# HGRN levels on the later half of each query block, gathered into one PSUM bank

### Which function is being tuned?

```python
S_t = diag(f_t) S_{t-1} + (1 - f_t) i_t^T          # state per head
o_t = S_t^T q_t
# the same, inside one chunk:
b = cumsum(log f)                                   # per key feature
decay = exp(b_t - b_s) if s <= t else 0
a[t, s] = sum_d q[t, d] * k[s, d] * decay[t, s, d]
o = a @ v
```

### What was edited?

For the levels 1 to 7 TensorE now moves only the 64 of 128 query columns that lie in the later halves of the blocks, so that the eight results of a round fill one bank of 512 columns, and one masked copy with matching strided views takes them over in place of two. The last round also writes one bank and is taken with one copy. The scaling of the queries now leaves out the earlier halves in every level round (before, in rounds 1, 2 and 3 of the first group and round 1 of the second, it went over both). Round 0 is as before.

```diff
--- before.py
+++ after.py
@@ -1217,14 +1217,23 @@
                     hh = 4 * s["grp"] + h
                     qv = qk[i % 2][:, 0, h, :]
                     kv_ = kh[:, hh, :] if r < 2 else qk[i % 2][:, 1, h, :]
-                    b = banks[h // 2]
-                    o = (h % 2) * 256
-                    if r <= LEVELS:
+                    if r == 0:
+                        o = (h % 2) * 256
                         for tt in range(2):
-                            last = nc.tensor.matmul(b[:, o + tt * P:o + (tt + 1) * P], kv_[:, tt * P:(tt + 1) * P],
-                                                    qv[:, tt * P:(tt + 1) * P], start=True, stop=True)
+                            last = nc.tensor.matmul(banks[h // 2][:, o + tt * P:o + (tt + 1) * P],
+                                                    kv_[:, tt * P:(tt + 1) * P], qv[:, tt * P:(tt + 1) * P],
+                                                    start=True, stop=True)
+                    elif r <= LEVELS:
+                        half = 1 << (r - 1)
+                        for tt in range(2):
+                            o = (2 * h + tt) * (P // 2)
+                            later = qv[:, tt * P:(tt + 1) * P].rearrange("p (b two c) -> p b two c", two=2, c=half)
+                            last = nc.tensor.matmul(banks[0][:, o:o + P // 2].rearrange("p (b c) -> p b c", c=half),
+                                                    kv_[:, tt * P:(tt + 1) * P], later[:, :, 1, :],
+                                                    start=True, stop=True)
                     else:
-                        last = nc.tensor.matmul(b[:, o:o + P], kv_[:, 0:P], qv[:, P:2 * P], start=True, stop=True)
+                        last = nc.tensor.matmul(banks[0][:, h * P:(h + 1) * P], kv_[:, 0:P], qv[:, P:2 * P],
+                                                start=True, stop=True)
                 last.then_inc(hg_scored, 1)
 
             def hvalues(s):
@@ -1809,7 +1818,7 @@
                     chain(vec.memset(decB[:, :, :], 1.0))
                     return
                 half, Fv, Bv, qv, kv_, qd, _kd = half_views(i)
-                lo = 0 if i < 4 or r == 1 else half
+                lo = half
                 vec.scalar_tensor_tensor(qd[:, :, lo:2 * half], qv[:, :, lo:2 * half], sc, Fv[:, :, lo:2 * half],
                                          ALU.mult, ALU.mult).then_inc(hg_qk, 1)
                 if r > LEVELS:
@@ -1837,15 +1846,19 @@
                     dve.wait_ge(hg_taken, i)
                 dve.wait_ge(hg_scored, i + 1)
                 banks = hg_banks[i % 2]
-                for j in range(2):
-                    if r <= LEVELS:
-                        m = hmask[:, r - 1:r, :] if r else ident[:, :].bitcast(U32).rearrange("p (a n) -> p a n", a=1)
-                        m = m.broadcast_to([P, 4, P])
+                if r == 0:
+                    m = ident[:, :].bitcast(U32).rearrange("p (a n) -> p a n", a=1).broadcast_to([P, 4, P])
+                    for j in range(2):
                         ins = vec.copy_predicated(probs[:, j, :].rearrange("p (a n) -> p a n", n=P), m,
                                                   banks[j][:, :].rearrange("p (a n) -> p a n", n=P))
-                    else:
-                        ins = vec.tensor_copy(probs[:, 2, 2 * j * P:(2 * j + 2) * P].rearrange("p (a n) -> p a n", n=P),
-                                              banks[j][:, :].rearrange("p (a n) -> p a n", n=2 * P)[:, :, 0:P])
+                elif r <= LEVELS:
+                    half = 1 << (r - 1)
+                    into = probs[:, 0:2, :].rearrange("p j (a b two c) -> p (j a) b two c", b=P // (2 * half), two=2, c=half)
+                    m = hmask[:, r - 1, :].rearrange("p (b two c) -> p b two c", two=2, c=half)[:, :, 1, :]
+                    ins = vec.copy_predicated(into[:, :, :, 1, :], m.unsqueeze(1).broadcast_to([P, 8, P // (2 * half), half]),
+                                              banks[0][:, :].rearrange("p (a b c) -> p a b c", a=8, c=half))
+                else:
+                    ins = vec.tensor_copy(probs[:, 2, :], banks[0][:, :])
                 ins.then_inc(hg_taken, 1)
 
             do = {"setup": setup, "lin": linear, "rt": rt_, "bc": bc, "cosr": cosr, "gain": gain, "shift": shift,
```

### What did one profiled run look like?

How to read it: one execution, slowest core, us unless ns; L and a number is a source line. 1 busy time by engine, 2 the same in 40 slices (tenths; PEclk the granted TensorE clock), 3 DMA queues, 4 the chain that set the end, 5 groups by cost and what they waited for, 6 DMA issues and landing times.

```text
span 1375.2 us, 22727 instructions
## 1 busy us (share of the span) xinstructions
PE 1237.3 (90%) x8638; PEld 1111.0 (81%) x8638; DVE 803.5 (58%) x1578; ACT 601.7 (44%) x1085; POOL 53.5 (4%) x51
## 2 busy tenths in 40 slices
PE   4999998988977898999998989999999879998886
PEld 4998897988977897988897988788767669887666
DVE  4765544658846865565666334655666464675563
ACT  4864346352221243433343334554555335563442
POOL 0000000001112000000000000000000000001000
PEclk9999999999978999999999988999999879889998
DMA  6454443442322452477874751211111114322100
GB/s 241 153 170 152 148 147 106 153 138 80 122 65 74 138 189 77 128 265 281 288 270 168 269 202 62 77 62 64 60 46 62 47 58 142 108 77 77 62 32 31
DMA packets 48396, 175.03 MB, mean 127 GB/s; under 512 B 5376, under 2 KB 6016, under 8 KB 47776
## 3 DMA queue, kind: packets, MB, share of 16 engines
q1 hardware_dynamic: 47664, 169.77, 36.7%
q0 software_dynamic: 624, 3.80, 0.8%
HBM read 172.50 MB, written 1.05 MB: 126 GB/s over the span
## 4 chain that ended last, share of the span: by engine, by line
PE 38%; issue 10%; DVE 6%; ACT 2%; POOL 0%; ACTq 0%; DVEq 0%; POOLq 0%
PE lin L1078 9%; PE lin L1080 8%; PE lin L1079 8%; PE score L1179 2%; PE o_bank L1201 2%; PE sum_bank L1142 2%; PE lin L1093 1%; PE lin L1094 1%; PE lin L1095 1%; PE score L1111 1%; DVE probs L1648 1%; PE sum_bank L1155 1%; PE pt_bank L1189 0%; DVE probs L1680 0%; DVE rstd L1615 0%
## 5 line engine op out<-in xcount | busy, mean ns | idle before, releaser
L1502 DVE TENSOR_TENSOR w_lo<-w_raw,w_hi 128x1024 fp32r<-128x1024 f32 (+1 forms) x272 | 328.6, 1214 | 239.9 <-ACT w_hi L1311 194.2
L1311 ACT CAST w_hi<-w_raw 128x1024 fp32r<-128x1024 f32 (+1 forms) x272 | 275.3, 1035 | 106.0 <-PE lin L1080 73.8
L1078 PE MATMUL lin<-XH,w_hi 128*128 128x256 f32 x448 | 130.8, 292 | 3.1 <-DVE w_lo L1502 3.1
L1080 PE MATMUL lin<-XH,w_lo 128*128 128x256 f32 x448 | 128.8, 287 | 0.0
L1079 PE MATMUL lin<-XL,w_hi 128*128 128x256 f32 x448 | 128.7, 287 | 0.0
L1078 PE MATMUL lin<-NH,w_hi 128*128 128x256 f32 x416 | 120.4, 290 | 1.4 <-DVE NL L1628 1.4
L1079 PE MATMUL lin<-NL,w_hi 128*128 128x256 f32 x416 | 117.6, 283 | 0.0
L1080 PE MATMUL lin<-NH,w_lo 128*128 128x256 f32 x416 | 117.6, 283 | 0.0
L1437 ACT ACTIVATE probs<-score,stat 128x512 f32<-128x512 f32 (+1 forms) x88 | 52.9, 606 | 112.3 <-DVE stat L1742 85.4
L1078 PEld LDWEIGHTS lin<-XH,w_hi 128*128 128x128 f32 x448 | 87.7, 196 | 6.1 <-issue 6.1
L1078 PEld LDWEIGHTS lin<-NH,w_hi 128*128 128x128 f32 x416 | 79.6, 191 | 14.5 <-issue 12.6
(11 more groups left out here) (343 smaller groups left out, 3166.3 us busy)
## 6 DMA issues: line engine op xcount, KB each, us to landing
w_raw<-in_ada SPq DMA_DIRECT2D x48, 512.0 KB, 5.7
w_raw<-in_w_out SPq DMA_DIRECT2D x32, 512.0 KB, 3.3
w_raw<-in_gate SPq DMA_DIRECT2D x22, 512.0 KB, 6.6
w_raw<-in_up SPq DMA_DIRECT2D x22, 512.0 KB, 3.6
w_raw<-in_ffn_out SPq DMA_DIRECT2D x16, 512.0 KB, 3.9
w_raw<-in_q SPq DMA_DIRECT2D x16, 512.0 KB, 3.5
w_raw<-in_z SPq DMA_DIRECT2D x16, 512.0 KB, 3.3
w_raw<-in_k SPq DMA_DIRECT2D x10, 512.0 KB, 3.4
```

Of the source, the lines that this page charges most:

```text
L1078: nc.tensor.matmul(bank[:, 0:W], wh, moving(H, kk), start=first, stop=False)
L1080: last = nc.tensor.matmul(bank[:, 0:W], wl, moving(H, kk), start=False, stop=final)
L1311: scal.copy(w_hi[:, i % HL, 0:n], raw[:, tile["i"] % RAW, 0:n]).then_inc(w_hi_ready, 1)
L1502: vec.tensor_sub(w_lo[:, i % HL, 0:n], raw[:, tile["i"] % RAW, 0:n], w_hi[:, i % HL, 0:n].bitcast(F32)).then_inc(w_lo_ready, 1)
```

### How long did it take before?

| | before |
|---|---|
| median of three runs | 1383.34 us (1377.36 to 1383.5) |
| profiled execution | 1376.95 us |
| its span | 1375.2 us |
| TensorE matmul (PE) busy | 1237.3 us, 90% |
| TensorE weight load (PEld) busy | 1111.0 us, 81% |
| VectorE (DVE) busy | 803.5 us, 58% |
| ScalarE (ACT) busy | 601.7 us, 44% |
| mean granted clock of TensorE | 0.95 |

### Did it help?

New time over old: 1.0029, so close to no change.

| | before | changed |
|---|---|---|
| median of 12 executions | 1383.45 us (1377.13 to 1386.5) | 1387.66 us |
| ratio | 1 | 1.0029, 95% interval 1.0016 to 1.0041 |
| the same again, 25 and 10 executions | 1383.43 us | 1384.86 us, ratio 1.0016 (1.0002 to 1.003) |

The changed kernel is slower, by 0.16 to 0.29%, about 2 to 4 us.

What follows compares the result with a forecast made beforehand. TensorE sets the rounds at about 2 us each; VectorE savings count only where TensorE waits, 5.7 us. 2.4 us in the tail plus 0.7 at the start, about 3 us off 1383.34, gives 1380 us, range 1372 to 1386.

Steps and rivals of the forecast that it cites:

- a clear loss: Whole kernel: the case that the change makes it slower by over 0.5%, chance 0.06.
- the two gains: HGRN rounds: 2.4 us from masked copies in the tail and about 0.7 us from one wait at the start.
- 64 columns should take as long as 128: Level products on TensorE: the weight load sets the time, about 1.06 us per eight, so halving columns buys nothing.
- a fall of the clock: TensorE in part of the rounds: less array movement lowers the granted clock; five such rounds cost 8 us, giving 1391 us.
- In the tail four copies of 0.6 us lie on the path, 2.4 us: Last rounds, without weight products: TensorE waits for VectorE, so removing about four masked copies saves 2.4 us.
- Strided operands cost like dense ones: Masked copies on VectorE: strided operands with the same 512 elements are priced like dense ones, 729 ns per copy.
- At the start one wait of 0.7 us closes: Start of the stretch of rounds: one wait of TensorE for VectorE disappears, worth about 0.7 us.

### Why was the prediction wrong?

It said 1380 us, 3 us faster, in a range of 1372 to 1386 us, with 0.06 for a clear loss; the changed kernel took 1387.66 us, 0.29% more (1384.86 us and 0.16% in a second comparison). The sign was wrong. That the effect is below 0.5%, as it said, is no success of its sum: neither of the two gains in it shows in the time, and the loss has a cause that the sum left out.

**The main cause** is TensorE's granted clock, which half columns lower. Of the last five level rounds the first follows a wait of TensorE of 3 us, and in the others TensorE has nothing beside the level products but a few broadcasts and waits of about 1.4 us. With 64 instead of 128 columns moved per weight load in these five rounds only, and nothing else changed, the kernel took 1385.59 us, ratio 1.0024 (1.001 to 1.0039), as much as the whole change. With half columns in all level rounds but the first, VectorE's work as before, it took 1387.37 us, ratio 1.0023, at a mean clock of 0.942. With all columns moved through the same strided views it took 1383.54 us, ratio 0.9992, at 0.947. Over all executions at hand the time at the low clock is 147 us before and 165 us with the change, so at most about 9 us are lost and 2 to 4 are measured. In the traces of the three kernels with half columns in the last rounds the first of these rounds takes 10.7 to 11.0 us, against 9.1 to 10.2 in the four others, and the clock falls inside the rounds behind it, to 0.90, 0.90 and 0.68 on average against 1.00 in all the others. How the loss divides between these rounds and the stages behind stays open: the products with the values, the norms and the projection took 51.8 us in the trace of the changed kernel against 47.4 before, but also 51.9 with all columns moved and only the masked copies changed. The Trainium skill, "TensorE: Matmul & The Clock Gate", Part 1, says that a monitor sets the clock by how busy the PE has been recently. This case agrees in that the clock is lower where the array does less, 0.942 against 0.947 over the executions with half and with all columns, though the engine shows as busy for as long or longer.

**64 columns should take as long as 128**, the prediction said, and as a duration that was right: sixteen weight loads with their matmuls took 1.86 us either way. The step that failed is the one from there to no effect. The columns left out saved no time, but without them the clock was low for longer, and the sum had no term for it. The prediction named a fall of the clock as the way to the slower side, 8 us and 1391 us, and gave it too little weight; it put five whole rounds at the low clock, which no trace shows.

**In the tail four copies of 0.6 us lie on the path, 2.4 us**, was the larger gain of the sum, and wrong. With one masked copy in place of two and nothing else but the last copy changed, the kernel took 1382.9 us, ratio 1.0004 (0.9989 to 1.0019), and the last rounds stayed 4.33 us apart. The prediction took TensorE's wait for the scaling of the queries to mean that VectorE is late, but VectorE itself had waited for TensorE: the chain is scaling of the queries, level products (1.86 us), broadcast of the norm sums (0.97 us), their copy (0.69 us), next scaling. The masked copies stand in its shadow. Where they did stand ahead of the scaling, before the last round, the scaling then ran beside GpSimd's product of the keys and took 1.24 us, not 0.67. The Trainium skill, "GPSIMD Engine Reference", section Specifications, says that GpSimd's SBUF interfaces are shared with VectorE and that instructions with two SBUF inputs contend; the scaling is one, and this trace agrees with 1.24 against 0.67 us.

**Strided operands cost like dense ones**, it assumed. That held from level 3 on (0.72 us) and failed for levels 1 and 2, where the one copy took about 1.3 us, nearly as much as the two before, with or without a product on GpSimd beside it (1.33 and 1.29 us).

**At the start one wait of 0.7 us closes**, the smaller gain, held: before, TensorE waited twice for a scaling into the second pair of banks, 2.1 us together; after, once, 1.4 us. With only the copies changed, and so the early scalings still over both halves, the wait stayed (2.0 us, twice). It was too small to show in the time.

### What carries over to other kernels?

Before narrowing matmuls whose weight loads set the pace, ask what it does to the clock: where TensorE had pauses and little other work, narrower matmuls saved nothing and the clock was low for longer (ratio 1.0024), while between dense weight products that loss did not appear (0.9977). Read a wait two steps back: an engine that "releases" TensorE may just have been released by TensorE, and then its other work is not on the path. Judge changes under half a per cent by the times and the mean clock of many executions, not by one trace: the kernel in which only the masked copies changed was 5 us behind in its trace, from the five rounds to the projection, and level with the kernel before in its median.

### What did the runs show of the hardware beyond that?

- Stages with the same order of work have very stable lengths: the 896 us behind the rounds were 894.5 to 895.7 us in seven traces. The part ahead of the rounds, which no edit touches, took 322.3 to 328.1 us, with a granted clock of 0.99 to 0.97; this scatter is larger than the effect under study.
- A masked copy of 512 elements from PSUM whose mask and target have runs of 1 or 2 elements took 1.29 to 1.33 us, and 0.70 to 0.75 us with longer runs or dense. With runs of 1 element it took 1.29 us with no product on GpSimd beside it and 1.33 us beside one, so the short runs alone cost it.
- The scaling of 512 elements with two SBUF inputs took 0.68 us alone and 1.24 to 1.27 us where about 0.7 us of it ran beside GpSimd's product (twice in the trace of the changed kernel, twice in that of the one with only the masked copies changed).
